# Mixture of experts: the loads of the lower expert weights are issued from ScalarE's queue instead of the sync engine's

### What is the reference?

```python
def hier_moe(x, w_rg, w_re, w1, w3, w2):
    ...
    def expert_block(args):
        xb, e = args
        hdn = jax.nn.silu(xb @ w1[e]) * (xb @ w3[e])
        return hdn @ w2[e]

    ys = lax.map(expert_block, (xs, block_e)).reshape(p_len, dm)
    out = jnp.zeros((t + 1, dm), ys.dtype).at[pad_tok].add(ys * pad_w[:, None].astype(ys.dtype))
    return out[:t].reshape(b, s, dm).astype(x.dtype)
```

### What was edited?

The lower loads move from the sync engine's program to ScalarE's. ScalarE reads the number of the expert itself and issues the two loads of w_down between take_x(n+1) and take_hid(n). They wait for the same uses of the buffers as before. The sync engine issues the upper loads alone, and right after the last of them load_early, which used to follow the last lower loads.

```diff
@@ expert_phase, block.sync
                     sp.wait_ge(h_used, 4 * (n - 1) + j + 1)
                     load_up(sp, k, w1, w3, e, j)
 
-            def load_y(n):
-                e = bass.ds(expert(n), 1)
-                for j in range(2):
-                    sp.wait_ge(y_used, 2 * (n - 1) + j + 1)
-                    load_down(sp, k, w2, e, j)
-
             N2 = blocks_less_2(sp)
             load_h(1)
             with sp.Fori(0, N2) as n:
                 load_h(n + 2)
-                load_y(n + 1)
-            load_y(N2 + 1)
             load_early(sp, k, *after)
@@ expert_phase, block.scalar
+            def load_y(n):
+                e = bass.ds(act.value_load(k.block_expert[0:1, bass.ds(n, 1)], min_val=0, max_val=N_EXPERTS - 1), 1)
+                for j in range(2):
+                    act.wait_ge(y_used, 2 * (n - 1) + j + 1)
+                    load_down(act, k, w2, e, j)
+
             N2 = blocks_less_2(act)
             act.preload_act_table(ACT.Silu)
             take_x(0)
@@
             with act.Fori(1, N2 + 2) as n:
                 gate(n)
                 take_x(n + 1)
+                load_y(n)
                 take_hid(n)
```

### What does the profiler show before the change?

How to read it: one execution, slowest core, us unless ns; L and a number is a source line. 1 busy time by engine, 2 the same in 40 slices (tenths; PEclk the granted TensorE clock), 3 DMA queues, 4 the chain that set the end, 5 groups by cost and what they waited for, 6 DMA issues and landing times. The chain is left out here.

```text
span 3080.3 us, 60642 instructions
## 1 busy us (share of the span) xinstructions
PE 2781.9 (90%) x24014; PEld 2188.7 (71%) x24014; DVE 1745.2 (57%) x3282; ACT 1243.3 (40%) x2039; POOL 301.4 (10%) x459
## 2 busy tenths in 40 slices
PE   7999896999879999999698999978888999978888
PEld 6787564777648888887486888755567888765557
DVE  4762777676151222222265677478955667559874
ACT  4332565885041010001164422268833322258861
POOL 0000562000021222222100000000000000000000
PEclk9999898999989999999899999989999999979989
DMA  5222754312368999999864133441044223260024
GB/s 182 92 75 71 238 174 141 94 50 81 113 265 307 388 382 382 387 380 379 283 219 140 55 110 113 157 130 28 1 151 157 69 93 110 90 217 14 14 85 141
DMA packets 226423, 504.76 MB, mean 164 GB/s; under 512 B 30336, under 2 KB 102848, under 8 KB 201536
## 3 DMA queue, kind: packets, MB, share of 16 engines
q1 hardware_dynamic: 202448, 448.57, 40.3%
q0 software_dynamic: 22640, 53.42, 6.4%
q10 hardware_dynamic: 1152, 0.27, 0.0%
HBM read 414.04 MB, written 93.66 MB: 165 GB/s over the span
## 5 line engine op out<-in xcount | busy, mean ns | idle before, releaser
L1949 PE MATMUL ps<-w_up,ex_xT 128*32 128x384 f32 x3072 | 342.2, 490 | 4.8 <-DMA w_up<-in_w_dram 3.8
L1951 PE MATMUL ps<-w_up,ex_xT 128*32 128x128 f32 x3072 | 346.5, 274 | 0.0
L1951 PEld LDWEIGHTS ps<-w_up,ex_xT 128*32 128x32 f32 x3072 | 332.5, 110 | 0.5
L1899 DVE TENSOR_TENSOR ex_hid<-ps,ex_act 32x128 f32<-32x128 f32 x96 | 28.2, 294 | 283.1 <-PE ps L1951 282.2
L927 ACT CAST next_w<-early 128x512 fp32r<-128x512 f32 x128 | 79.7, 623 | 256.6 <-PE ps L1245 219.4
L1976 PE MATMUL ps<-w_down,ex_hT 128*32 128x512 f32 (+1 forms) x1536 | 175.0, 491 | 3.6 <-DVE ex_y L1913 2.8
L1978 PE MATMUL ps<-w_down,ex_hT 128*32 128x256 f32 x768 | 175.0, 382 | 0.0
L1029 DVE TENSOR_TENSOR next_w<-early,next_w 128x512 fp32r<-128x512 f32 x128 | 88.2, 690 | 134.7 <-ACT next_w L927 133.9
L694 PE MATMUL ps<-mix_in_wh,mix_in_xh 128*128 128x512 f32 x384 | 152.4, 397 | 7.2 <-DVE mix_in_xl L474 3.7
L695 PE MATMUL ps<-mix_in_wl,mix_in_xh 128*128 128x512 f32 x384 | 150.6, 392 | 0.0
L696 PE MATMUL ps<-mix_in_wh,mix_in_xl 128*128 128x512 f32 x384 | 150.4, 392 | 0.0
(11 more groups left out here) (515 smaller groups left out, 7389.8 us busy)
## 6 DMA issues: line engine op xcount, KB each, us to landing
w_up<-in_w_dram SPq DMA_DIRECT2D x128, 1024.0 KB, 14.1
w_down<-in_w_dram SPq DMA_DIRECT2D x64, 1024.0 KB, 14.6
proj<-in_st SPq DMA_DIRECT2D x104, 256.0 KB, 2.0
da_w_ada<-in_w_ada_dram SPq DMA_DIRECT2D x32, 768.0 KB, 4.2
in_right<-in_w_in_dram SPq DMA_DIRECT2D x16, 1024.0 KB, 5.8
early<-in_w_in_dram SPq DMA_DIRECT2D x14, 1024.0 KB, 5.9
x<-proj SPq DMA_DIRECT2D x24, 512.0 KB, 6.2
proj<-mix_in_out SPq DMA_DIRECT2D x40, 256.0 KB, 2.0
```

What stands on the lines that cost most here:

```text
L1949: pe.matmul(o[group(g), :], tokens[g], wh[j][:, q, 0:HM], start=first, stop=end)
L1951: last = pe.matmul(o[BR:P, g * HQ:(g + 1) * HQ], tokens[g], wh[j][:, q, HM:], start=first and g == 0, stop=end, skip_group_check=True)
```

### What were the times without the change?

| | before |
|---|---|
| median of 3 runs | 3084.22 us (3083.78 to 3089.58) |
| the profiled execution's own time | 3082.31 us |
| its span in the trace | 3080.3 us |
| mean granted TensorE clock | 0.948 of full speed |
| busy over the span: TensorE matmul / ScalarE / VectorE | 90% / 40% / 57% |
| w_up loads in the trace | 128 of 1 MB, median 14.1 us from issue to landing |
| w_down loads in the trace | 64 of 1 MB, median 14.6 us from issue to landing |

### What did the forecast say?

The prediction took the DMA engines, with TensorE close behind, to bound the expert loop. Terms of 0 us per block, 0 to +5.4 us and 0 to -5 us gave about -1 on 3084.2: 3083 us, range 3070 to 3096.

### Faster or slower?

Change in run time: +0.15%.

The kernel became slower by about 0.15%: 3089.59 us median (3084.61 to 3095.90, 20 runs) against 3086.05 us (3079.70 to 3091.79, 20 runs). The ratio is 1.0015, with a 95% interval of 1.0008 to 1.0022. The profiled executions lie further apart (spans 3090.1 and 3080.3 us) because the phases ahead of and behind the experts happened to be a few us longer too.

The account below looks back on a forecast made before the run.

Parts of the forecast that it names:

- What bounds the loop: In the expert loop: the DMA engines bound it, share 1.02 at 385 GB/s, with TensorE close behind, busy all 100 us.
- the rival that two queues supply the engines better: In the expert loop: two queues give back at most the 18.5 us of TensorE's weight waits, about 3066 us.
- ScalarE's issues cost the path nothing: In the expert loop: 64 issues move to ScalarE, which waits about 5 us before each hT copy anyway; no cost.
- The steady state costs nothing since the engines stay full: In the loop's steady state: up to five loads outstanding keep the DMA engines full, 0 us per block.
- Lower loads pass upper ones: In the loop's transfers: a lower load overtakes upper ones TensorE wants first, making an upper load up to 5.4 us late once.
- The strongest way to the slower side: In the expert loop: reordered loads make TensorE wait 0.5 us more in each of 32 blocks, giving 3100 us.
- At the end the upper loads may stay late: At the loop's end: the delay of the upper loads may remain, 0 to +5.4 us.
- load_early fills a hole and frees the last scatters: At the loop's end: load_early leaves at about 1479 us, fills the 1495 to 1500 us hole, avoids scatters: 0 to -5 us.
- The sum, -1 us: Over the whole kernel: all terms together give about -1 us on 3084.2 us.

### Why was the prediction wrong?

The main cause of the measured outcome is that the transfers of the weights run about 1% slower once they come from two hardware queues, in a loop whose DMA engines are full. From 1000 to 1480 us the engines' share is 1.02 with one queue and with two, but they move 383 GB/s with one and 379 GB/s with two. The loop grew from 552.7 to 560.3 us, all of it in the middle (blocks 5 to 28: 413.7 to 422.1 us). At its end 3 us came back, because load_early, the next phase's first weights, was issued earlier. The phase grew by 4.5 us, and the kernel by 3.5 us (ratio 1.0015, 1.0008 to 1.0022).

- **What bounds the loop: right.** The prediction named the DMA engines, with TensorE close behind. With half of the matmuls left out and one queue the loop lost only 5.3 of its 552.7 us. TensorE's waits for weights were read as 18.5 us. That leaves out those of the matmuls themselves, and the whole is 23.2 us. Nothing in the forecast hangs on it but the bound of the rival that two queues supply the engines better, which didn't happen.
- **ScalarE's issues cost the path nothing: right.** It took 62 of the 64 lower loads; the two of the first block stay with the sync engine. Its wait for TensorE before each copy of hT stayed at 161.0 us in total (164.1 before).
- **The steady state costs nothing since the engines stay full: wrong.** This is the step that failed. The engines did stay full (1.02), but the prediction took it that full engines move the same bytes, 385 GB/s. The term was put at 0 us per block. The loop measured +7.6 us with the whole change, +4.8 us with the second queue alone (loop 557.5 us, 3090.30 us against 3085.16), and +5.4 us with every other load on each queue (558.1 us, 3090.42 us). The price is in line with the rate: 1% of 553 us is 5.5 us. A rival with two queues that supply the engines better was given; the same mechanism with the other sign was not.
- **Lower loads pass upper ones: happened, but it isn't what costs.** TensorE's idle time ahead of upper weights rose from 11.6 to 29.2 us and ahead of lower ones fell from 11.6 to 6.1 us. The Trainium skill, page "DMA: Bandwidth & Descriptors", section "Queues, rings and completion order", says that each DMA engine goes round between the queues for which it has work. The trace agrees in that the median lower load landed 10.5 us after its issue instead of 14.6. But with the loads split so that each queue has half of either kind (13.5 and 16.7 us of waits), the kernel took 3090.42 us, the same as with the lower loads alone on the second queue (3090.30 us). The strongest way to the slower side, 0.5 us per block from reordering and 3100 us, had the direction but over four times the size of the 3.5 us measured, and its mechanism found no support. A share of the order in the 7.6 us isn't excluded: no run changed the order of transfer within one queue and kept the engines full, and the three loops with two queues lie between 557.5 and 560.3 us, with one trace of each.
- **At the end the upper loads may stay late, 0 to +5.4 us: nothing of it was seen.** The last four steps of the loop took 73.2 us before and 72.4 us after.
- **load_early fills a hole and frees the last scatters, 0 to -5 us: right.** Moved forward alone it took the kernel to 3081.12 us, 4.0 us under before (0.9988, 0.9980 to 0.9997). VectorE's wait of 10.12 us for the scatter of the last block but one became one of 7.93 us for TensorE there, and of 6.94 us with the whole change. With the second queue alone, and load_early late, it stayed a wait of 9.50 us for the scatter. The time of issue was foreseen at about 1479 us and was 1489.85 us, since the phase began 2.7 us later in that trace and the slower loop came to its end later still.
- **The sum, -1 us:** it held the gain of about 3 to 4 us at the right size and missed the 5 to 8 us of slower transfers. The time of 3089.6 us lies inside the forecast range of 3070 to 3096 us, on the side opposite to the forecast. The change also stayed within 0.2%, which was held the likeliest (0.50), but that is luck: a loss that the sum doesn't have was partly made up by the gain that it has.

Shown is that full DMA engines move less in this loop with a second hardware queue, in three arrangements (379, 381 and 380 GB/s, against 383 and 384 in the two with one queue) and also with TensorE at half work, where the rate fell from 385 to 377 GB/s. Why the packets take longer isn't settled. Switching between queues and two streams that meet in memory would both look like this, and no run tells them apart. Nor is it known why the loss grows along the loop, from 1 GB/s between 1100 and 1200 us to 9 between 1400 and 1480 (there the two kernels with one queue have 378 and 382 GB/s, the three with two queues 369, 374 and 376), or why the kernel before falls from 385 to 378 GB/s there by itself, while with half of its matmuls it holds 384 to 385.

### What carries over to other kernels?

Where the DMA engines are full, expect nothing from spreading loads over two issuing engines, and measure: one queue in the order in which buffers are freed and used was the fastest here, and a share of 1.02 in both traces hid a loss of 1% in GB/s. So compare bytes moved as well as busy shares, over a long stretch. The issue order within a queue should be the order in which its waits are satisfied: with two lower loads put ahead of upper ones whose buffers came free first, the kernel took 3249.31 us instead of 3085.16. When a change has two parts, price them apart: here the useful one (the next phase's load ahead of the last loads of the loop, -4.0 us) needed no second queue.

### What did the runs show of the hardware that was not expected?

- Full engines have no fixed rate. From 1000 to 1480 us, at a share of 1.02, the same loads moved at 383 and 384 GB/s from one hardware queue beside GpSimd's, and at 379, 381 and 380 GB/s from two; with TensorE at half work it was 385 against 377. With one queue it also fell within the loop, from 385 GB/s (1100 to 1200 us) to 378 (1400 to 1480 us). The Trainium skill, page "DMA: Bandwidth & Descriptors", section "Issuing engines are not separate DMA queues", says that starting transfers on several engines at once saves only the time to initiate them. The traces agree that no bandwidth is gained, and here the move cost some.
- A single queue that waits for a buffer not yet free, with free buffers behind it, took the engines' share from 1.02 to 0.82 (293 GB/s) and cost 164 us.
